# One GpSimd instruction in place of four for the remainder of a weight chunk

## The chip, the cores and the metric

The kernel runs on one core of a Trainium2 chip. The metric is the device time of one execution in microseconds (us); the median of three runs is used. Engines carry the names of the profile: PE is the matrix engine and PEld its weight load, DVE the vector engine, ACT the scalar engine, POOL the GpSimd engine, SP the engine whose queue issues most loads. L333 is line 333 of the kernel.

## The reference

The program is a small network over 512 tokens of width 1024, in float32. It has three blocks one after the other:

```python
# block 1, layer 0: softmax attention with forget gates, 16 heads of 64
u = rms_norm(h, norm_pre[0]);  y = fox_mixer(u, att_w_in, att_b_f, att_w_out)
# block 1, layer 1: a gated linear recurrence, 8 heads of 128
u = rms_norm(h, norm_pre[1]);  y = hgrn2_mixer(u, rec_w_in, lb, rec_out_norm, rec_w_out)
# after each layer
h = h + rms_norm(y, norm_post[layer])
h = h + (p[layer] @ ple_w_proj[layer]) * sigmoid(h @ ple_w_gate[layer])
# block 2: modulation from c, one projection, two attentions, a feed-forward net
mod = silu(c) @ w_ada + b_ada
proj = (rmsnorm(x) * (1 + sc1) + sh1) @ w_in        # attention over the 128 best keys, and stick-breaking attention
x = x + ga1 * rmsnorm((sigmoid(ga) * ya + sigmoid(gb) * yb) @ w_out)
x = x + ga2 * rmsnorm(relu(h @ w_ff1) ** 2 @ w_ff2)
```

Nearly all work is products of the 512 tokens with weight matrices of some 1024 columns.

## The kernel before

**Products in three parts.** A float32 operand is split into a high part in the matmul's own format (fp32r) and a remainder of the same format. A product is then three matmuls (the helper `three`, L350 to L361): high times high, high times remainder, remainder times high. Of the activations, ACT writes the high part `xh` or `yh` and DVE the remainder `xl` or `yl` (L1201, L1194), or DVE writes both.

**Weight chunks.** Weights come in 114 chunks, 110 of them of 512 rows by 512 columns (or 1024 by 256), which lie in the memory as 128 partitions by 2048 values; four chunks are half as large. Each passes through four engines, in the same order for all of them. SP issues the load into `w_raw` (`load`, L262) when the slot is free. ACT copies it to `w_hi` (`high`, L777), at a place in its program that is written out by hand. POOL forms `w_raw - w_hi` and writes it over `w_raw`, where it is called `w_lo` (L333); this is all that POOL does. PE waits for `w_ready`, uses the chunk, and raises `w_free`. There are three slots. A chunk feeds 48 matmuls of 512 columns in most stages.

**Order around the change.** Every engine runs its own instructions in the order in which they are written, and waits on counters that the others raise. PE waits for a chunk as a whole: only the last of POOL's instructions for a chunk raises `w_ready`. SP's queue mixes, in the first 150 us, the chunks with 24 loads of `w_ada` (`load_ada`, L283), which DVE multiplies and adds up (`modulation`, L1368 and L1370) and frees again.

**Stages that the prediction speaks of.** `tv0`, `tv1` and `tv2` begin a layer: DVE adds the gated part to `h` (`add_gated`, L1277 and L1278), normalises rows (`unit_rows`, L1216), and PE transposes them and multiplies by the first two chunks of the layer; PE's first matmul there waits for the remainder of the first 128 tokens (L1201). `rope_tile` (L1520, L1521, L1523) rotates a tile of 128 by 512 on DVE; `choose(q)` (L1561 to L1573) finds the 128 largest of 256, 384 or 512 scores a token, by 16 rounds of MAX8 and MATCH_REPLACE8 with some full-width instructions before and after. Their order on DVE is a copy (L1575), choose(1), four rotations, choose(2), four rotations, choose(3), and then the attention `top`, for whose first scores PE waits (L474).

Of the kernel before, what the change touches and what calls it, by code (L numbers as in the profile page):

```python
# [35 lines left out]
F32 = mybir.dt.float32  # L36
F32R = mybir.dt.float32r
I32 = mybir.dt.int32
ALU = mybir.AluOpType
# [59 lines left out]
def build(nc, a):  # L99
    ctx = ExitStack()  # L100
    with ctx:
# [3 lines left out]
        def sem(name):  # L105
            return ctx.enter_context(nc.semaphore(name))
# [17 lines left out]
        raw, wh, wlo = [], [], []  # L124
# [84 lines left out]
        w_split, w_ready, w_free = sem("w_split"), sem("w_ready"), sem("w_free")  # L209
# [28 lines left out]
        def rows_of_chunk(c):  # L238

            return 2 if c in [BASE[f"mid{l}"][1] + n for l in range(2) for n in range(2)] else 4  # L240
# [86 lines left out]
        @block.gpsimd  # L327
        def _(pool):
            for c in range(CHUNKS):
                s, kn = c % SLOTS, rows_of_chunk(c)  # L330
                pool.wait_ge(w_split, c + 1)
                for k in range(kn):
                    ins = pool.tensor_tensor(wlo[s][:, k, :], raw[s][:, k, :], wh[s][:, k, :].bitcast(F32), ALU.subtract)  # L333
                ins.then_inc(w_ready, 1)

# [2 lines left out]
        def _(pe):  # L340
# [61 lines left out]
            def norm_and_values(name, ready):  # L402

                n0, c, _, _ = BASE[name]
                for t in range(2):
                    turn(n0 + TV_T[t], t, tok["D"], (ready, t + 1))
                for m in range(TT):
                    n = n0 + TV_V[m]
                    pe.wait_ge(*emptied(n0 + TV_T[m] + 1))
                    wait_bank(n)  # L410
                    for ch in range(2):
                        if m == 0:
                            pe.wait_ge(w_ready, c + (ch + 1))
                        for k in range(4):
                            mm = three(bank(n), (c + ch) % SLOTS, k, xh, xl, 4 * ch + k, m, False,
                                       ch == 0 and k == 0, ch == 1 and k == 3)
                        if ch == 0 and m == TT - 1:
                            mm.then_inc(w_free, 1)
                    mm.then_inc(bank_full, 1)
                    if m == TT - 1:  # L420
                        pe.drain().then_inc(w_free, 1)
                    if m < 2:
                        turn(n0 + TV_T[m + 2], m + 2, tok["D"], (ready, m + 3))
# [118 lines left out]
            def out_and_ple(l):  # L542


                groups(f"outa{l}", 1, False, act_h=yh, act_l=yl, ready=split_of("at1") if l else (sg("fox_split"), 0))
                n = BASE[f"pt{l}"][0]
                pe.wait_ge(sg(f"p_in{l}"), 16)
                for k in range(2):
                    wait_bank(n + k)
                    for t in range(TT):  # L550
                        tr = pe.transpose(bank(n + k)[:, t * P:t * P + P], tok_p[:, t, k * P:k * P + P], ident[:, :])
                    tr.then_inc(bank_full, 1)
                if l == 0:
                    n = BASE["modt"][0]
                    wait_bank(n)
                    pe.wait_ge(sg("mod_ready"), 1)
                    pe.transpose(bank(n)[:, 0:P], small[:, :], ident[:, :]).then_inc(bank_full, 1)
                groups(f"outb{l}", 1, False, act_h=yh, act_l=yl)
                n0, c0, _, _ = BASE[f"mid{l}"]
                pe.wait_ge(*emptied(BASE[f"pt{l}"][0] + 1))  # L560
                for half in range(2):
                    group(n0 + 8 * half, c0 + half, False, act_h=p_h, act_l=p_l, chunks=1, kn=2)
                    for t in (2 * half, 2 * half + 1):
                        turn(n0 + MID_T[t], t, h, (sg(f"post{l}"), t + 1))
                groups(f"pg{l}", 2, False, tile_ready=lambda m: emptied(n0 + MID_T[m] + 1))
# [62 lines left out]
            def rope_group(n, c):  # L628

                group(n, c, True)  # L630
                for m in range(4):
                    permuted(n + 4 + m, n + m, perm, ev[:, m, :])

            n, c, _, _ = BASE["qi2"]
            group(n, c, True)
            wait_bank(n + 4)
# [1127 lines left out]
```

## Time and profile before

| | |
|---|---|
| time, median of three runs | 1750.77 us (1750.70, 1750.77, 1754.70) |
| the profiled execution | 1752.57 us, span 1750.8 us from first to last instruction |
| PE busy | 1627.1 us, 93% of the span |
| DVE, ACT, POOL busy | 850.6, 600.8 and 590.2 us |
| chain of work that ended last | PE 80%, DVE 11%, ACT 3%, DMA 2%, POOL 0% |
| granted PE clock | 0.97 of full speed, mean over the span |

The span is what the rows below divide; 1.8 us lie around it. A busy time says how long an engine had work, not that the work was waited for: the chain, followed back from the last instruction, says that.

### The profile page before, as it was taken

The numbers are of one execution on the slowest core, as the hardware profiler recorded it, in microseconds if no ns is written. First come the engines' busy times: TensorE is split into PE (matmuls) and PEld (weight loads), VectorE is DVE, ScalarE is ACT, GpSimd is POOL, SyncE is SP. The second block draws the span as 40 slices with busy tenths as digits, with TensorE's granted clock in tenths as the row PEclk, the third lists the DMA queues.
The fourth block names the chain that finished last, engine by engine and source line by source line (L and its number), as shares of the span: only waits on it lengthen the run. The fifth ranks groups of instructions, "written<-read, shape, count | busy, mean of one in ns | idle before, by whom it ended". The sixth has DMA issues, their size and how long they took to land.

```text
span 1750.8 us, 20255 instructions
## 1 busy us (share of the span) xinstructions
PE 1627.1 (93%) x7865; PEld 1272.2 (73%) x7865; DVE 850.6 (49%) x1574; ACT 600.8 (34%) x1050; POOL 590.2 (34%) x452
## 2 busy tenths in 40 slices
PE   5899999997999799699799998999999799999997
PEld 4788666786888677578686776666678577777776
DVE  3787465235252566653606996523364532222224
ACT  4231466343222122245324234554343321222222
POOL 3445121343344121134332542221144244444441
PEclk9998999999999999899899999999999799999999
DMA  6866110232233110023231231110124132222231
GB/s 237 288 242 215 49 49 25 73 114 79 72 97 96 51 35 25 25 72 133 72 100 62 73 97 55 49 48 25 34 88 132 60 97 96 93 84 90 96 97 73
DMA packets 85280, 157.38 MB, mean 90 GB/s; under 512 B 2704, under 2 KB 20544, under 8 KB 85184
## 3 DMA queue, kind: packets, MB, share of 16 engines
q1 hardware_dynamic: 81184, 146.81, 25.3%
q10 hardware_dynamic: 4000, 9.27, 1.4%
q8 instruction: 63, 1.03, 0.3%
q14 instruction: 33, 0.27, 0.0%
HBM read 153.94 MB, written 2.12 MB: 89 GB/s over the span
## 4 chain that ended last, share of the span: by engine, by line
PE 80%; DVE 11%; ACT 3%; issue 3%; DMA 2%; POOL 0%; SPq 0%; DVEq 0%; ACTq 0%
PE banks L359 10%; PE banks L360 9%; PE banks L361 9%; PE banks L355 9%; PE banks L357 8%; PE banks L356 8%; PE banks L449 3%; PE banks L451 3%; PE banks L450 3%; PE banks L587 2%; PE banks L719 2%; PE banks L474 2%; PE banks L489 2%; PE banks L499 2%; DMA w_raw<-att_w_in_dram 1%
## 5 line engine op out<-in xcount | busy, mean ns | idle before, releaser
L333 POOL TENSOR_TENSOR w_lo<-w_raw,w_hi 128x512 fp32r<-128x512 f32 x448 | 590.0, 1350 | 1130.2 <-ACT w_hi L777 1130.2
L777 ACT ACTIVATE w_hi<-w_raw 128x2048 fp32r<-128x2048 f32 (+1 forms) x114 | 214.5, 1882 | 215.5 <-DMA w_raw<-w_ff_dram 149.3
L355 PE MATMUL banks<-xh,w_hi 128*128 128x512 f32 x672 | 266.4, 396 | 5.8 <-issue 4.0
L356 PE MATMUL banks<-xl,w_hi 128*128 128x512 f32 x672 | 263.8, 393 | 0.0
L357 PE MATMUL banks<-xh,w_lo 128*128 128x512 f32 x672 | 263.8, 393 | 0.0
L359 PE MATMUL banks<-w_hi,xh 128*128 128x512 f32 x384 | 156.0, 406 | 19.7 <-DVE xl L1201 13.5
L359 PE MATMUL banks<-w_hi,yh 128*128 128x512 f32 x384 | 151.6, 395 | 6.6 <-issue 4.2
L355 PEld LDWEIGHTS banks<-xh,w_hi 128*128 128x128 f32 x672 | 127.5, 190 | 39.3 <-issue 11.1
L360 PE MATMUL banks<-w_lo,xh 128*128 128x512 f32 x384 | 153.3, 399 | 0.0
L361 PE MATMUL banks<-w_hi,xl 128*128 128x512 f32 x384 | 152.9, 398 | 0.0
L361 PE MATMUL banks<-w_hi,yl 128*128 128x512 f32 x384 | 149.8, 390 | 0.0
L360 PE MATMUL banks<-w_lo,yh 128*128 128x512 f32 x384 | 149.7, 390 | 0.0
L356 PEld LDWEIGHTS banks<-xl,w_hi 128*128 128x128 f32 x672 | 127.6, 190 | 26.8 <-issue 0.5
L357 PEld LDWEIGHTS banks<-xh,w_lo 128*128 128x128 f32 x672 | 127.4, 190 | 26.9
L785 ACT ACTIVATE ev<-banks 128x512 f32<-128x512 f32 x84 | 50.1, 596 | 257.5 <-PE banks L357 213.1
L449 PE MATMUL banks<-xh,w_hi 128*128 128x512 f32 x256 | 113.6, 444 | 4.9 <-DVE slot_D L1601 2.4
L359 PEld LDWEIGHTS banks<-w_hi,xh 128*128 128x128 f32 x384 | 74.4, 194 | 41.3 <-DVE xl L1201 14.6
L451 PE MATMUL banks<-xh,w_lo 128*128 128x512 f32 x256 | 102.2, 399 | 0.0
L450 PE MATMUL banks<-xl,w_hi 128*128 128x512 f32 x256 | 102.0, 398 | 0.0
L359 PEld LDWEIGHTS banks<-w_hi,yh 128*128 128x128 f32 x384 | 72.1, 188 | 28.7 <-DVE yl L1194 7.4
L1659 DVE TENSOR_TENSOR ev<-ev 128x512 f32<-128x512 f32 x32 | 22.2, 693 | 134.6 <-ACT ev L785 134.6
L361 PEld LDWEIGHTS banks<-w_hi,xl 128*128 128x128 f32 x384 | 74.3, 193 | 16.2
(309 smaller groups left out, 2454.9 us busy)
## 6 DMA issues: line engine op xcount, KB each, us to landing
w_raw<-w_ff_dram SPq DMA_DIRECT2D x32, 1024.0 KB, 5.2
w_raw<-w_in_dram SPq DMA_DIRECT2D x22, 1024.0 KB, 5.1
w_raw<-att_w_in_dram SPq DMA_DIRECT2D x16, 1024.0 KB, 7.7
work_hi<-w_ada_dram SPq DMA_DIRECT2D x16, 1024.0 KB, 7.5
w_raw<-rec_w_in_dram SPq DMA_DIRECT2D x16, 1024.0 KB, 5.5
work_lo<-w_ada_dram SPq DMA_DIRECT2D x8, 1024.0 KB, 6.3
w_raw<-ple_w_gate_dram SPq DMA_DIRECT2D x8, 1024.0 KB, 5.2
w_raw<-att_w_out_dram SPq DMA_DIRECT2D x4, 1024.0 KB, 5.0
```

The lines of the kernel that those rows point to most:

```text
L333: ins = pool.tensor_tensor(wlo[s][:, k, :], raw[s][:, k, :], wh[s][:, k, :].bitcast(F32), ALU.subtract)
L355: pe.matmul(out, w_h, x_h, start=start, stop=False)
L356: pe.matmul(out, w_h, x_l, start=False, stop=False)
L357: return pe.matmul(out, w_l, x_h, start=False, stop=stop)
L359: pe.matmul(out, x_h, w_h, start=start, stop=False)
L360: pe.matmul(out, x_h, w_l, start=False, stop=False)
L361: return pe.matmul(out, x_l, w_h, start=False, stop=stop)
L449: pe.matmul(ps[:, 7, :], w_h, xh[:, k, :], start=k == 0, stop=False)
L450: pe.matmul(ps[:, 7, :], w_h, xl[:, k, :], start=False, stop=False)
L451: mm = pe.matmul(ps[:, 7, :], w_l, xh[:, k, :], start=False, stop=k == 7)
L777: act.activation(wh[s][:, 0:kn, :], raw[s][:, 0:kn, :], ACT.Copy).then_inc(w_split, 1)
L785: act.activation(dst, ps[:, n % 8, :], func, **kw).then_inc(free["A"], 1)
```

## The change

POOL's loop over the four parts of a chunk becomes one instruction over all of them. It reads and writes the same values and raises the same counter.

```diff
             for c in range(CHUNKS):
                 s, kn = c % SLOTS, rows_of_chunk(c)
                 pool.wait_ge(w_split, c + 1)
-                for k in range(kn):
-                    ins = pool.tensor_tensor(wlo[s][:, k, :], raw[s][:, k, :], wh[s][:, k, :].bitcast(F32), ALU.subtract)
-                ins.then_inc(w_ready, 1)
+                pool.tensor_tensor(wlo[s][:, 0:kn, :], raw[s][:, 0:kn, :], wh[s][:, 0:kn, :].bitcast(F32), ALU.subtract).then_inc(w_ready, 1)
```

These are POOL's instructions for the first chunks before the change (`w_lo_51` to `w_lo_53` are the three slots, x4 counts equal instructions in a row):

```order
L333 TENSOR_TENSOR w_lo_51<-w_raw,w_hi 128x512 x4
L333 TENSOR_TENSOR w_lo_52<-w_raw,w_hi 128x512 x4
L333 TENSOR_TENSOR w_lo_53<-w_raw,w_hi 128x512 x4
L333 TENSOR_TENSOR w_lo_51<-w_raw,w_hi 128x512 x4
L333 TENSOR_TENSOR w_lo_52<-w_raw,w_hi 128x512 x4
```

And these are the same chunks after it, with two of the half-size chunks that come later (`ple_w_proj`) at the end:

```order
L332 TENSOR_TENSOR w_lo_51<-w_raw,w_hi 128x2048
L332 TENSOR_TENSOR w_lo_52<-w_raw,w_hi 128x2048
L332 TENSOR_TENSOR w_lo_53<-w_raw,w_hi 128x2048
L332 TENSOR_TENSOR w_lo_51<-w_raw,w_hi 128x2048
L332 TENSOR_TENSOR w_lo_52<-w_raw,w_hi 128x2048
...
L332 TENSOR_TENSOR w_lo_53<-w_raw,w_hi 128x1024
L332 TENSOR_TENSOR w_lo_51<-w_raw,w_hi 128x1024
```

POOL goes from 448 such instructions to 114; nothing moves on the other engines.

## Rows read from the trace of the kernel before

**Rows 1.** The page's costliest groups: POOL's only work.

```profile
L333 POOL TENSOR_TENSOR w_lo<-w_raw,w_hi 128x512 fp32r<-128x512 f32 x448 | 590.0, 1350 | 1130.2 <-ACT w_hi L777 1130.2
```

**Rows 2.** Waits of PE: us in total, times, longest us.

```profile
PE banks L399 <- DVEq L1219: 33.0, 9, 13.9
PE banks L359 <- DVE xl L1201: 13.5, 3, 5.4
...
PE banks L359 <- POOL w_lo L333: 4.6, 1, 4.6
PE banks L474 <- DVE stat L1329: 3.1, 1, 3.1
```

**Rows 3.** Timeline of POOL: start us, us, what, x count [idle before].

```profile
40.05 5.71 POOL L333 TENSOR_TENSOR w_lo<-w_raw,w_hi 128x512 fp32r<-128x512 f32 x4 [12.94 <-ACT w_hi L777]
58.29 6.03 POOL L333 TENSOR_TENSOR w_lo<-w_raw,w_hi 128x512 fp32r<-128x512 f32 x4 [12.54 <-ACT w_hi L777]
...
80.97 5.01 POOL L333 TENSOR_TENSOR w_lo<-w_raw,w_hi 128x512 fp32r<-128x512 f32 x4 [8.47 <-ACT w_hi L777]
```

**Rows 4.** Timeline of tv1: POOL, DVE, and PE's first matmul.

```profile
429.14 5.85 POOL L333 TENSOR_TENSOR w_lo<-w_raw,w_hi 128x512 fp32r<-128x512 f32 x4 [14.86 <-ACT w_hi L777]
...
425.66 0.69 DVE L1278 TENSOR_TENSOR h<-h,ev 128x512 f32<-128x512 f32 x1
...
429.58 1.38 DVE L1277 TENSOR_TENSOR ev<-ev,slot_A 128x512 f32<-128x512 f32 x1 [1.69 <-ACT ev L785]
430.99 1.64 DVE L1278 TENSOR_TENSOR h<-h,ev 128x512 f32<-128x512 f32 x1
432.87 1.29 DVE L1201 TENSOR_TENSOR xl<-banks,xh 128x512 fp32r<-128x512 f32 x2 [0.25 <-DVE h L1278]
...
434.21 0.80 PE L359 MATMUL banks<-w_hi,xh 128*128 128x512 f32 x1 [5.11 <-DVE xl L1201]
```

**Rows 5.** The same place in tv2: POOL, DVE, PE.

```profile
862.47 5.85 POOL L333 TENSOR_TENSOR w_lo<-w_raw,w_hi 128x512 fp32r<-128x512 f32 x4 [15.09 <-ACT w_hi L777]
...
864.33 1.64 DVE L1278 TENSOR_TENSOR h<-h,ev 128x512 f32<-128x512 f32 x1
...
867.55 0.79 PE L359 MATMUL banks<-w_hi,xh 128*128 128x512 f32 x1 [2.99 <-DVE xl L1201]
```

**Rows 6.** Chain of work, 36 to 70 us: start us, us, what.

```profile
44.60 1.45 DVE work_lo L1368
...
56.29 1.93 ACT w_hi L777
...
58.29 6.04 POOL w_lo L333 x4
```

**Rows 7.** Timeline of POOL and DVE before and in choose(1) and the rotations.

```profile
983.75 13.33 POOL L333 TENSOR_TENSOR w_lo<-w_raw,w_hi 128x512 fp32r<-128x512 f32 x8 [10.98 <-ACT w_hi L777]
...
962.94 1.09 DVE L1575 COPY slot_A<-causal_mask 128x128 f32<-128x128 f32 x1
964.07 1.29 DVE L1561 COPY slot_A<-slot_A 128x256 f32<-128x256 f32 x1
965.39 0.43 DVE L1563 MAX8 max<-slot_A 128x8 f32<-128x256 f32 x1
...
997.66 0.69 DVE L1523 TENSOR_TENSOR slot_B<-slot_B,ev 128x512 f32<-128x512 f32 x1
```

**Rows 8.** Timeline at the end of choose(3): POOL, DVE.

```profile
1057.46 6.82 POOL L333 TENSOR_TENSOR w_lo<-w_raw,w_hi 128x512 fp32r<-128x512 f32 x4 [12.21 <-ACT w_hi L777]
...
1057.91 1.38 DVE L1567 TENSOR_SCALAR slot_A<-slot_A,max 128x512 f32<-128x512 f32 x1
...
1064.87 0.43 DVE L1573 TENSOR_SCALAR slot_A<-slot_A 128x512 f32<-128x512 f32 x1
```

**Rows 9.** Timeline of the attention `top`: DVE, and PE's use of its result.

```profile
1083.03 2.50 DVE L1338 TENSOR_SCALAR ev<-ev,stat 128x128 f32<-128x128 f32 x2
...
1088.34 0.44 PE L489 MATMUL banks<-ident,ev 128*128 128x128 f32 x2
```

## The prediction

> **What bounds the kernel now.** Three views, in this order. The costliest groups say what POOL does: 448 subtractions, 590 us in all, and 1130 us of waiting for ACT's copy, so POOL is seldom the late one [rows 1]. The waits of PE say whether PE feels POOL: it waited for it once, 4.6 us, in the first 70 us; the waits that stand above it are for DVE, at the head of a layer [rows 2]. PE is busy 93% of the span, so a POOL that is faster by itself can bring 4.6 us at most. The third view, the timeline, shows what the other two hide: POOL and DVE delay each other. The same four subtractions take 5.01 us at 80.97 us and 6.03 at 58.29 [rows 3], and DVE's L1278 takes 0.69 us with POOL idle and 1.64 with POOL at work [rows 4]. That exchange is what the change alters, so the prediction is about where DVE waits.
>
> **How long one subtraction keeps DVE out.** In tv1 POOL begins at 429.14 and DVE's L1277 at 429.58. L1277 has the size of L1278, so I take 0.69 us of its 1.38 as its own and it began in fact at 430.27: 1.13 us after POOL's start. L1278 is issued at 430.99 and ends at 432.63, so it began at 431.94, 0.98 us after L1277 ended [rows 4]. DVE and POOL alternate, one instruction each. A subtraction of 512 columns keeps DVE out for 0.98 us when it was already queued, 0.15 more counted from its start. Not every DVE instruction is hit: L1201, which reads PSUM and one buffer, takes 1.29 us for two inside POOL's burst [rows 4], and MAX8 0.43 [rows 7].
>
> **What is removed and what is added.** 334 instructions go. Alone, one in the four is spaced by 5.01 / 4 = 1.25 us, of which 0.98 keep DVE out and 0.27 do not [rows 3, 4]. The trace has no subtraction of 2048 columns. From above: four times 1.13 = 4.5 us of keeping DVE out and a length of 5.0 us, if nothing is saved but the seams. From below: if the 0.15 us at the start is spent again inside each 0.98, 4 x 0.83 + 0.3 = 3.6 us, and a length of 3.8. I take the value between that the row of alternation gives: 4 x 0.98 + 0.15 = 4.07 us from POOL's start, and a length of 4 x 0.98 + 0.27 = 4.2 us. I also take it that DVE is kept out for the whole instruction, as it is now for the whole of 512 columns.
>
> On this the Trainium skill (SBUF — State Buffer, section on its two separate sides) says that a DVE instruction with two SBUF inputs and a GpSimd instruction that reads SBUF exclude each other, and that whoever comes first has the shared ports until its instruction ends; the rows of alternation agree for 512 columns, and no run here shows it for 2048. It speaks against this change: the seams at which DVE now slips in are gone. The same skill (GPSIMD Engine Reference, section on elementwise performance) has 4497 ns for such an instruction of 2048 float32 columns; with it the sum below would be about +4.7 us in place of +3.2.
>
> **The sum, place by place.**
> - *Start.* PE waits 4.6 us for chunk 3, whose subtraction takes 6.04 us from 58.29, disturbed by DVE [rows 2, 6]. One instruction that started first isn't disturbed: 4.2 us, 1.8 earlier. Its load waits in SP's queue for DVE's L1368, which ends at 46.05 behind the burst of 40.05 [rows 3, 6]. There POOL is first held by a DVE instruction until about 40.9, then keeps DVE out to 40.9 + 3.9 = 44.8; three tiny instructions and 0.5 us for L1368 follow, about 45.8: 0.2 earlier. Together **-2.0 us**. PE runs from there without a wait of size, so it passes on.
> - *tv1.* POOL begins at 429.14, 0.44 us before L1277. L1277 can begin at 433.21 and L1278 ends at 433.21 + 0.69 + 0.03 + 0.69 = 434.62 in place of 432.63. L1201 is next on DVE, and PE waits for that alone [rows 4]. **+2.0 us.** ACT is not in it: its copies for this place are done.
> - *tv2.* The same: 862.47 + 4.07 + 1.41 = 867.95 in place of 864.33 + 1.64 = 865.97 [rows 5]. **+2.0 us.**
> - *choose and the rotations.* Here DVE is the bound, and PE waits 3.1 us for it at the end [rows 2]. Two bursts of POOL follow each other without a pause here. L1575 now waits for one subtraction and L1561 for the next [rows 7]; then each would wait for a whole chunk, 2 x (3.92 - 0.98) = 5.9 us late in all. The rotations then meet the bursts of 983.75: eight instructions of 0.69 that alternate with eight subtractions over 13.33 us [rows 7]. A DVE that is 5.9 us late is still in choose(1) then, mostly in MAX8, which isn't hit, and meets the two long instructions at choose(1)'s end only; I work out that it finishes the rotations about 3 us late. Its last meeting is at 1057.46. The long instruction ends at 1061.53; now L1567 waits from 1057.91 and L1573 starts at 1064.87, 6.96 us, of which three waits of some 0.95 (L1567 1.38 against 0.43 for L1573 of its kind) make 2.8 [rows 8]. Alone that is 4.1 us, and the instruction before L1567, 0.5 us, now also falls behind POOL if DVE is late: 1061.5 + 0.5 + 4.1 = 1066.1. **+1.2 us**, whatever the lateness before, as long as it is under some 4 us.
> - *At nothing.* The feed-forward net: its DVE work reads PSUM or falls outside the bursts. The attention `top`: two instructions L1338 now take 2.50 us from 1083.03; they would end near 1081.69 + 4.07 + 0.6 = 1086.4, and PE uses them at 1088.34 [rows 9]; without these 1.9 us it would cost up to 0.9 us, and as much in the stage's other bursts. The `w_ada` sums, the recurrence's scans and the merge: DVE waits once for 4 us where it waited four times for about 1, and PE is not waiting there.
>
> Sum: -2.0 + 2.0 + 2.0 + 1.2 = **+3.2 us**. With the lower hold it is -2.7 + 3.0 + 0.7 = +1.0, with the upper -1.0 + 4.9 + 1.7 = +5.6. The profiled execution took 1752.57 us (span 1750.8) and would take 1755.8; the median of the three runs lies 1.8 lower, so **1754.0 us**. A measurement here can tell 0.3%, 5.3 us: the likeliest verdict is no change, on the slow side.
>
> **Rivals.**
> - *A, slower: DVE doesn't win back its lateness in choose.* The place is 962 to 1065 us. If the rotations still meet the bursts, or the long hold is 4.5 us or more, the 5.9 us reach PE. Sum -2.0 + 4.0 + 5.9 = +7.9, 1758.7 us. It decides from a lateness of about 4 us at choose(3)'s end. For it: DVE is without slack there. Against it: eight waits of 0.95 us vanish from the rotations.
> - *B, no hold: DVE gets in between inside a long instruction*, as it does now between the short ones. Then tv1, tv2 and choose stay, and the start gives up to its -2.0: 1748.8 us. For it: the trace only shows 512 columns. Against it: inside 512 columns DVE never gets in.
> - *C, faster: fewer exchanges.* The two lose much to each other now: POOL's mean is 1.35 us against 1.25 alone, 45 us over 448 instructions [rows 1, 3], and DVE waits 0.95 for each such meeting, up to four in a burst; if most long instructions are met once and late, the head of the layers and choose together win 6 us or more: 1744 us. Against it: tv1 and tv2 have POOL start half a us before DVE, the worst place.
> - *D: the change does nothing that counts*: the one wait of PE stays, for the load and not for POOL ends it. 1750.8 us. Against it: the chain goes through all four subtractions there [rows 6].
>
> **Chances and range.** My sum between +1.0 and +5.3: 0.45; the same sum beyond +5.3, towards the upper hold: 0.10; A 0.25; B 0.10; C 0.05; D 0.05. Faster by over 0.3%: C and the tail of B, 0.06. Slower by over 0.3%: A and the upper hold, 0.35. Within: 0.59. The range takes in B's end and A's: 1749 to 1759.5 us; the likeliest case by itself spans 1751.8 to 1756.4.
>
> **What the profile after would show.** POOL's 2048 columns near 4.2 us, at times near 4.9 when a DVE instruction is ahead of it. PE's wait for POOL before 64 us down from 4.6 to about 2.6. L1277 at the head of tv1 and tv2 about 4.3 us long (0.69 now alone), and PE's wait for L1201 there 2 us longer each. L1575 and L1561 each near 4 us, the rotations near 0.69. If L1277 stays near 1.4, B holds; if PE waits 9 us before `top`, A does. The prediction is wrong if the long instruction takes 5 us or more, or if its start against DVE moves: ACT's copy sets it, and half a us decides who is first.

## The result, and the profile of the changed kernel

The change makes the kernel slower: 1759.37 us in the median of seven runs (1757.67 to 1763.82), beside 1751.58 us for the kernel before (seven runs, 1750.70 to 1754.70). The ratio is 1.0042, with a 95% interval of 1.0031 to 1.0054, so about +7.4 us. The time lies at the upper edge of the forecast range, 5.4 us above the forecast, and more than 0.3% above before, where the likeliest verdict was no change (a chance of 0.59, against 0.35 for slower). The profiled execution took 1761.42 us with a span of 1759.6 us; the one of before, 1752.57 and 1750.8.

Lines of the changed kernel are two lower than before's: L1275 and L1276 are the multiply and the add of `add_gated`, L1199 writes `xl`, L1518 to L1521 rotate, L1559 to L1571 are `choose`.

POOL's group on the page answers to [rows 1] (busy us, mean ns; then its idle time and what ended it):

```profile
L332 POOL TENSOR_TENSOR w_lo<-w_raw,w_hi 128x2048 fp32r<-128x2048 f32 (+1 forms) x114 | 520.4, 4569 | 1208.1 <-ACT w_hi L775 1207.8
```

POOL does the same work in 70 us less, and PE is served by it at the start only. The waits of PE answer to [rows 2] (total, times, longest, us):

```profile
PE banks L397 <- DVEq L1217: 32.9, 9, 13.9
PE banks L357 <- DVE xl L1199: 18.0, 3, 7.1
...
PE banks L472 <- DVE stat L1327: 8.6, 1, 8.6
...
PE banks L357 <- POOL w_lo L332: 3.7, 2, 3.4
```

The wait for POOL fell by 0.9 us. The two waits for DVE rose by 4.5 and 5.5 us. Together that is +9.1 us, and the spans lie 8.8 us apart with PE's busy time unchanged (1627.1 us before, 1626.9 now): all the loss is in stretches where PE waits for DVE, an engine whose program was not touched.

The head of tv1, in timelines of POOL, DVE and PE (start us, us, what, in brackets the idle time before it), answers to [rows 4]:

```profile
427.38 4.50 POOL L332 TENSOR_TENSOR w_lo<-w_raw,w_hi 128x2048 fp32r<-128x2048 f32 x1 [15.68 <-ACT w_hi L775]
...
427.82 4.61 DVE L1275 TENSOR_TENSOR ev<-ev,slot_A 128x512 f32<-128x512 f32 x1 [1.69 <-ACT ev L783]
432.46 0.69 DVE L1276 TENSOR_TENSOR h<-h,ev 128x512 f32<-128x512 f32 x1
433.40 1.29 DVE L1199 TENSOR_TENSOR xl<-banks,xh 128x512 fp32r<-128x512 f32 x2 [0.24 <-DVE h L1276]
...
434.74 0.79 PE L357 MATMUL banks<-w_hi,xh 128*128 128x512 f32 x1 [7.10 <-DVE xl L1199]
```

The multiply shows as 4.61 us long. Of that 0.69 is its own work, the time that the add behind it takes, so it began at 427.82 + 4.61 - 0.69 = 431.74: 4.36 us after POOL, when POOL's instruction was as good as over (431.88). From the multiply's issue to PE's first matmul it is now 434.74 - 427.82 = 6.92 us, before it was 434.21 - 429.58 = 4.63 [rows 4]: 2.3 us lost. At tv2 the same rows, which answer to [rows 5], show it again (DVE, then PE, whose gap was 2.99 us):

```profile
864.58 4.62 DVE L1275 TENSOR_TENSOR ev<-ev,slot_A 128x512 f32<-128x512 f32 x1 [0.43 <-ACT ev L783]
...
871.51 0.79 PE L357 MATMUL banks<-w_hi,xh 128*128 128x512 f32 x1 [5.28 <-DVE xl L1199]
```

The choose stage answers to [rows 7, 8]. POOL first, then DVE's last weighted sum before the copies, the end of choose(1), the last rotation with the one before it, the first cast at the end of choose(3), and PE's first matmul of the attention `top`:

```profile
967.27 4.61 POOL L332 TENSOR_TENSOR w_lo<-w_raw,w_hi 128x2048 fp32r<-128x2048 f32 x1 [14.85 <-ACT w_hi L775]
...
988.04 9.21 POOL L332 TENSOR_TENSOR w_lo<-w_raw,w_hi 128x2048 fp32r<-128x2048 f32 x2 [8.92 <-ACT w_hi L775]
...
1039.47 5.06 POOL L332 TENSOR_TENSOR w_lo<-w_raw,w_hi 128x2048 fp32r<-128x2048 f32 x1 [16.50 <-ACT w_hi L775]
...
1061.77 4.61 POOL L332 TENSOR_TENSOR w_lo<-w_raw,w_hi 128x2048 fp32r<-128x2048 f32 x1 [9.25 <-ACT w_hi L775]
...
967.28 5.15 DVE L1541 SCALAR_TENSOR_TENSOR slot_A<-slot_B,stat,slot_A 128x512 f32<-128x512 f32 x1
...
988.39 4.41 DVE L1564 TENSOR_SCALAR slot_A<-slot_A,max 128x256 f32<-128x256 f32 x1
992.83 4.58 DVE L1565 TENSOR_SCALAR slot_A<-slot_A,max 128x256 f32<-128x256 f32 x1
...
1037.81 0.69 DVE L1519 TENSOR_TENSOR ev<-ev,slot_D 128x512 f32<-128x512 f32 x1
...
1039.98 5.10 DVE L1519 TENSOR_TENSOR ev<-ev,slot_D 128x512 f32<-128x512 f32 x1
...
1069.91 0.49 DVE L1564 TENSOR_SCALAR slot_A<-slot_A,max 128x512 f32<-128x512 f32 x1
...
1075.66 1.65 PE L472 MATMUL banks<-slot_B 64*128 64x384 f32 x4 [8.60 <-DVE stat L1327]
```

Read the two rows of L1519 together: the same instruction takes 0.69 us, and 5.10 us half a microsecond after POOL has begun at 1039.47. Before, the rotations were over when this burst came, as these rows of the kernel before show (POOL; DVE's end of the last rotation and the first cast at the end of choose(3); PE):

```profile
1035.17 10.08 POOL L333 TENSOR_TENSOR w_lo<-w_raw,w_hi 128x512 fp32r<-128x512 f32 x8 [15.65 <-ACT w_hi L777]
...
1032.59 0.69 DVE L1523 TENSOR_TENSOR slot_B<-slot_B,ev 128x512 f32<-128x512 f32 x1
...
1057.39 0.49 DVE L1566 TENSOR_SCALAR slot_A<-slot_A,max 128x512 f32<-128x512 f32 x1
...
1065.90 0.92 PE L474 MATMUL banks<-slot_B 64*128 64x384 f32 x4 [3.14 <-DVE stat L1329]
```

PE's gap grows from 3.14 to 8.60 us.

At the start, which answers to [rows 3, 6], one row of POOL and one of PE:

```profile
59.35 4.51 POOL L332 TENSOR_TENSOR w_lo<-w_raw,w_hi 128x2048 fp32r<-128x2048 f32 x1 [13.28 <-ACT w_hi L775]
...
63.92 0.50 PE L357 MATMUL banks<-w_hi,xh 128*128 128x512 f32 x1 [3.43 <-POOL w_lo L332]
```

POOL begins 1.06 us later than before, and PE goes on 0.45 us earlier (63.92 in place of 64.37). Of the 1.06 us, 0.74 stood already at the first burst (40.79 in place of 40.05). PE was granted 0.91 of full speed from 56 to 76 us, where it had 0.83. At the lower of the clock's two levels, 1.2 GHz (granted 0.50 from 64 to 70 us before), PE's matmuls of 512 columns follow each other every 0.43 us, at the upper, 2.4 GHz, every 0.23. Behind the gap they do so every 0.43 us until about 70.5 us in the kernel before, and from about 65 until 68.4 us now. So the start gains by a shorter gap and by a shorter stretch at the lower clock.

### The profile page after: what moved, and what is told of

The parts are those of the page before. It is cut to its first block, busy times and chain, and to the rows that moved or that the text cites. A ratio compares the mean times of both kernels' runs of the same rounds, so it can differ in the third digit from the quotient of the medians.

```text
span 1759.6 us, 19921 instructions
## 1 busy us (share of the span) xinstructions
PE 1626.9 (92%) x7865; PEld 1271.7 (72%) x7865; DVE 883.6 (50%) x1574; ACT 601.4 (34%) x1050; POOL 520.6 (30%) x118
## 4 chain that ended last, share of the span: by engine, by line
PE 57%; DVE 14%; PEld 14%; issue 7%; ACT 4%; DMA 2%; PEldq 1%; POOL 1%; POOLq 0%; DVEq 0%; SPq 0%; ACTq 0%
PE banks L357 6%; PE banks L359 6%; PE banks L358 6%; PE banks L353 5%; PE banks L354 5%; PE banks L355 5%; PE banks L447 3%; PEld banks L353 3%; PE banks L449 3%; PEld banks L354 3%; PE banks L448 3%; PEld banks L355 3%; PE banks L585 2%; PE banks L717 2%; PEld banks L357 2%
## 5 line engine op out<-in xcount | busy, mean ns | idle before, releaser
L332 POOL TENSOR_TENSOR w_lo<-w_raw,w_hi 128x2048 fp32r<-128x2048 f32 (+1 forms) x114 | 520.4, 4569 | 1208.1 <-ACT w_hi L775 1207.8
L1668 DVE TENSOR_TENSOR slot_B<-slot_B,banks 128x512 f32<-128x512 f32 x52 | 35.8, 688 | 101.4 <-PE banks L359 101.4
```

The lines of the kernel that those rows point to most:

```text
L332: pool.tensor_tensor(wlo[s][:, 0:kn, :], raw[s][:, 0:kn, :], wh[s][:, 0:kn, :].bitcast(F32), ALU.subtract).then_inc(w_ready, 1)
```

## Experiments

**Theory T**: a POOL instruction keeps DVE's instructions on the memory out for its whole length, so a long one costs as much as its length wherever DVE meets it ahead of a wait of PE: tv1, tv2 and the choose stage. **Rivals.** R1: the remainder comes later, or the clock is lower, wherever the instruction is long, and DVE is not the cause. R2: the heads are the cause, and the choose stage only carries their lateness on. R3: what is lost goes with the length of one instruction.

All kernels change POOL's loop alone, so their line numbers lie some lines off those of before; the tiles' names say which instruction a row is. `rows` is how many parts of 512 columns one instruction takes; chunk 27 is the second of tv1, 53 the second of tv2, 57 to 67 are those of the choose stage. The common edit:

```diff
-                for k in range(kn):
-                    ins = pool.tensor_tensor(wlo[s][:, k, :], raw[s][:, k, :], wh[s][:, k, :].bitcast(F32), ALU.subtract)
+                rows = ...
+                for k in range(0, kn, rows):
+                    ks = slice(k, min(k + rows, kn))
+                    ins = pool.tensor_tensor(wlo[s][:, ks, :], raw[s][:, ks, :], wh[s][:, ks, :].bitcast(F32), ALU.subtract)
```

What was measured; the time of before is that of the same chip (26 or 28 runs; 7 for the change, 11 for the last three). The last three columns are totals of the waits of PE in one profiled execution: for `xl` (tv0, tv1 and tv2), before `top`, and for POOL (all but at most 0.3 us of it at the fourth chunk).

| kernel | us, median | before | ratio, 95% interval | `xl` | `top` | POOL |
|---|---|---|---|---|---|---|
| before | | | 1 | 13.5 | 3.1 | 4.6 |
| the change | 1759.37 | 1751.58 | 1.0042, 1.0031 to 1.0054 | 18.0 | 8.6 | 3.7 |
| e1_two | 1754.90 | 1752.41 | 1.0022, 1.0012 to 1.0031 | 17.9 | 7.2 | 3.5 |
| e2_four_at_heads | 1750.98 | 1752.41 | 0.9989, 0.9979 to 0.9998 | 13.0 | 3.1 | 3.5 |
| e3_long_tv | 1755.40 | 1752.41 | 1.0019, 1.0011 to 1.0028 | 17.3 | 3.1 | 4.7 |
| e4_long_choose | 1758.98 | 1752.41 | 1.0034, 1.0021 to 1.0047 | 13.7 | 8.6 | 4.6 |
| e5_wait_tv | 1751.83 | 1752.21 | 0.9998, 0.9989 to 1.0007 | 9.7 | 8.6 | 3.5 |
| e6_wait_65 | 1754.69 | 1752.21 | 1.0020, 1.0011 to 1.0029 | 18.3 | 4.9 | 3.4 |
| e7_long_start | 1750.68 | 1752.21 | 0.9991, 0.9982 to 1.0000 | 13.4 | 3.1 | 3.4 |
| e8_best | 1746.88 | 1752.21 | 0.9972, 0.9960 to 0.9983 | 10.6 | 0.4 | 3.6 |
| e9_after_norm | 1741.51 | 1751.74 | 0.9946, 0.9933 to 0.9959 | 10.5 | 0.3 | 3.5 |
| e10_norm_four | 1740.81 | 1751.74 | 0.9941, 0.9928 to 0.9954 | 10.3 | 0.3 | 4.0 |
| e11_waits_only | 1743.03 | 1751.74 | 0.9953, 0.9941 to 0.9964 | 10.9 | 0.3 | 4.6 |

**e2_four_at_heads**: where is the loss?

```diff
+                rows = 1 if c in (27, 53) or 57 <= c <= 67 else 4
```

> Long instructions everywhere except at the second chunk of tv1 and of tv2 and at the eleven chunks of the choose stage, which have four of 512 columns again. Theory T: the loss sits at these places alone and the start keeps its gain, so the time is 1.8 us below before, about 1749.8 us (1749 to 1751). Rival R1 (the remainder comes later for PE, or the clock is lower, wherever the instruction is long): 101 of 114 chunks are still long, so the time stays near that of the change, 1757 to 1759 us.

Some 1.9 us faster than before (ratio 0.9989, interval 0.4 to 3.7 us), as T has it. 101 of the 114 chunks are still long, and the loss is gone: R1 falls, and the whole price sits in 13 chunks.

**e3_long_tv, e4_long_choose, e7_long_start**: the three places one at a time.

```diff
+                rows = 4 if c in (27, 53) else 1        # e3
+                rows = 4 if 57 <= c <= 67 else 1        # e4
+                rows = 4 if c < 12 else 1               # e7
```

> The long instruction at two chunks only, the second of tv1 and the second of tv2; four of 512 columns everywhere else. Theory T: each head loses 2.3 us at once and some 0.3 us more in the half-clock stretch behind it, 4.6 to 5.3 us in all, about 1756.5 us. Rival R2 (a late head also makes DVE late in the choose stage, and that is where most is lost): 1758 to 1760 us, with a gap of PE before the attention of the top part that is longer than before's by several us. Rival R1: two chunks of 114 change nothing, 1751.6 us.

> The long instruction at the eleven chunks of the choose stage only. Theory T: DVE is held at the ends of the rounds and at the last rotation and is 5.4 us later at the attention of the top part, with up to 0.8 us more from the half-clock stretch behind it; the time is 1756 to 1758 us. Rival R2, that the loss in the choose stage is only what the late heads of tv1 and tv2 set off: they are not late here, and the time is 1751 to 1752 us. My forecast of the choose term as it stood: 1752.8 us.

> The long instruction at the first 12 chunks only, four of 512 columns elsewhere. Theory T: POOL's bursts of the start are 4.5 us where they were 6.0, the gap of PE in which it waits for the remainder is shorter, and the half-clock stretch behind it ends sooner: 1.8 us below before, about 1749.8 us. Rival: the gain of the start was the later load of the chunk (it came 1 us later in the profile of the change) and not the instruction: no change, 1751.6 us.

e3: ratio 1.0019, about +3.3 us with an interval of 1.9 to 4.9. From the multiply to PE's matmul tv1 takes 437.45 - 430.52 = 6.93 us, as in the change, and the gap of PE at tv2 is 5.28 us again; before `top` PE waits 3.1 us as in the kernel before. The 4.6 us of the two heads are inside the interval and above its middle; the executions lie between 1752.57 and 1757.82, which settles the size no better. R1, which has no change here, falls, and so does R2: late heads leave the choose stage as it was.

e4: ratio 1.0034, +6.0 us, interval 3.7 to 8.2, with both heads as before. The rows of DVE (the last of the weighted sums, the last rotation, the next copy) and of PE:

```profile
960.83 7.58 DVE L1545 SCALAR_TENSOR_TENSOR slot_A<-slot_B,stat,slot_A 128x384 f32<-128x384 f32 x4
968.56 0.23 DVE L1577 COPY slot_A<-causal_mask 128x128 f32<-128x128 f32 x1
...
1035.99 5.09 DVE L1523 TENSOR_TENSOR ev<-ev,slot_D 128x512 f32<-128x512 f32 x1
...
1071.65 1.65 PE L476 MATMUL banks<-slot_B 64*128 64x384 f32 x4 [8.59 <-DVE stat L1331]
```

The gap before `top` is 8.59 us, to 0.01 us that of the change. The loss of the choose stage is its own, and the forecast's +1.2 us for it is refuted where nothing else was changed. The first row holds the first meeting: the last of its four instructions was issued at 963.27, 0.01 us after POOL had begun (963.26), and ended with the row at 968.41.

e7: ratio 0.9991, about -1.6 us, interval -3.2 to 0.0, at the price that T names. The POOL instruction of chunk 3 begins at 59.24 there, as late as in the change, so e7 alone does not part the instruction from the load; e3 does, which has four short ones there, begins at 59.44 and keeps PE's wait of 4.7 us. The parts add up: -1.6 + 3.3 + 6.0 = +7.7 us, and the change measured +7.4.

**e1_two**: one cut in the middle.

```diff
+                rows = 2
```

> The remainder of every chunk in two instructions of 1024 columns. Theory T: DVE gets in only between two POOL instructions, so a cast or copy of DVE that meets a burst is held by about 2.2 us (half of the 4.36 us that tv1's multiply was held in the profile of the change), but at tv1 both instructions of DVE, the multiply and the add, then meet one each, so about 2 us are lost there, as with the long instruction; the time is 1753 to 1758 us, the multiply and the add of tv1 both at about 2.3 us. Rival R3, the loss is in proportion to the length of the instruction: half of the change's +7.5 us, about 1755 us, with one held instruction at each head. Rival R1, the loss comes from the remainder being ready later for PE, not from DVE: POOL's waits of PE grow, the order of DVE's instructions doesn't matter, about 1755 us. The time alone hardly tells them apart; the rows at tv1 do.

POOL, DVE and PE's first matmul at tv1:

```profile
427.41 5.09 POOL L335 TENSOR_TENSOR w_lo<-w_raw,w_hi 128x1024 fp32r<-128x1024 f32 x2 [15.41 <-ACT w_hi L779]
...
427.85 2.45 DVE L1279 TENSOR_TENSOR ev<-ev,slot_A 128x512 f32<-128x512 f32 x1 [1.69 <-ACT ev L787]
430.33 2.71 DVE L1280 TENSOR_TENSOR h<-h,ev 128x512 f32<-128x512 f32 x1
...
434.64 0.79 PE L361 MATMUL banks<-w_hi,xh 128*128 128x512 f32 x1 [7.27 <-DVE xl L1203]
```

Both instructions of DVE are held, each by one half. The multiply began at 427.85 + 2.45 - 0.69 = 429.61, 2.20 us after POOL, and from the multiply to PE it takes 434.64 - 427.85 = 6.79 us, 2.16 more than before and 0.13 less than with one long instruction. At the heads R3 falls: half the length costs them as much, because a second instruction of DVE pays for the second half. In all the kernel is at +3.9 us, which is R3's number (1754.90 against its 1755) and inside T's range as well, so the time alone decides nothing. The profiled executions show where the difference from the change lies: the span is 6.9 us shorter (1752.7 against 1759.6), of which 2.2 are idle time of PE, 1.4 of these before `top`, where PE waits 7.2 us, and 4.7 are busy time (1622.2 against 1626.9) at a mean granted clock of 0.972 in place of 0.967. So most of it is PE's clock; why the clock was higher is not shown.

**e5_wait_tv**: the long instruction kept, the meeting taken away by order.

```diff
+                if c in (27, 53):
+                    pool.wait_ge(sg("pg0_h" if c == 27 else "pg1_h"), 8)
+                rows = 4
```

> Long instructions everywhere, as in the change, but at the second chunk of tv1 and of tv2 POOL waits until DVE has finished the multiply and the add of that stage. Theory T: the multiply and the add both take 0.69 us, which gives back the 2.3 us that the change lost at each head and the 1.6 us that the kernel before lost there, so some 4 us at each head, 8 in all: about 1751 to 1752 us, where the change has 1759.4. Rival R1 (the remainder is too late for PE): the wait makes it later still, by some 5 us at each head, and the time is above the change's, 1760 us or more, with PE waiting for POOL there.

Ratio 0.9998: the change's loss is paid back, though not at the places where it arose: PE's waits for `xl` fall below those of before (9.7 us against 13.5), and the 8.6 us before `top` stay. DVE, POOL and PE at tv1:

```profile
428.31 0.69 DVE L1281 TENSOR_TENSOR ev<-ev,slot_A 128x512 f32<-128x512 f32 x1 [1.69 <-ACT ev L789]
429.04 0.69 DVE L1282 TENSOR_TENSOR h<-h,ev 128x512 f32<-128x512 f32 x1
...
430.03 4.55 POOL L337 TENSOR_TENSOR w_lo<-w_raw,w_hi 128x2048 fp32r<-128x2048 f32 x1 [17.86 <-DVEq L1284]
...
431.32 0.79 PE L363 MATMUL banks<-w_hi,xh 128*128 128x512 f32 x1 [2.62 <-DVE xl L1205]
```

From the multiply to PE 3.01 us, against 6.92 in the change and 4.63 before. POOL starts 1.3 us before PE's first matmul here and is still in time, since the first matmuls of the head belong to the chunk before: PE's longest wait for a remainder outside the start is 0.3 us, so R1's other half, the late remainder, falls too.

**e6_wait_65**: the same for the last rotation.

```diff
+                if c == 65:
+                    pool.wait_ge(ev_free, BASE["qka2"][2] + 12)
+                rows = 4
```

> Long instructions everywhere, and at one chunk of the choose stage POOL waits until DVE's last rotation is done, so that this rotation no longer meets the long instruction. Theory T: the rotation falls from 5.10 to 0.69 us, DVE is 4.4 us less late behind it; since a later burst then falls elsewhere in the rounds, 2 to 4.4 us of it reach the end: 1755 to 1757.5 us. Rival R2 (the lateness is that of the heads and is carried along): 1759.4 us, as the change. If the POOL burst behind it then meets the casts at the last round's end, the gain is spent there and the time is also the change's; the rows of DVE in that stretch show which.

Ratio 1.0020, +3.5 us, 3.9 less than the change. The rows of DVE (the last rotation, the first cast at the end of the last round) and of PE:

```profile
1035.44 0.69 DVE L1525 TENSOR_TENSOR ev<-ev,slot_D 128x512 f32<-128x512 f32 x1
...
1060.97 1.09 DVE L1570 TENSOR_SCALAR slot_A<-slot_A,max 128x512 f32<-128x512 f32 x1
...
1067.32 1.65 PE L478 MATMUL banks<-slot_B 64*128 64x384 f32 x4 [4.86 <-DVE stat L1333]
```

The last rotation takes 0.69 us, and PE's gap before `top` is 4.86 us in place of 8.60. So the meeting of the last rotation, 4.4 us in the rows of the change, is worth 3.7 us at PE, and is the larger part of what the choose stage lost; 0.6 us went to the cast, which now meets the burst behind.

**e8_best, e9_after_norm, e10_norm_four, e11_waits_only**: order at all the places, with long and short instructions.

```diff
+                if c in (27, 53):
+                    pool.wait_ge(sg("pg0_h" if c == 27 else "pg1_h"), 8)
+                if c == 67:
+                    pool.wait_ge(sg("top_max"), 1)      # e8; sg("top_norm"), 2 in e9, e10 and e11
+                rows = 1 if 57 <= c <= 66 else 4        # e8 and e9; up to 67 in e10; rows = 1 in e11
```

> Long instructions except at ten chunks of the choose stage, where there are four of 512 columns; the waits for DVE at the second chunks of tv1 and tv2, and one before the last chunk of the choose stage for the end of DVE's third round. Theory T: the start's -1.8 us, the heads' -1.6 us each, and the two held casts at the end of the last round that the kernel before paid (+2.8 us): about 1743.7 us, ratio 0.9955. Rival R1: late remainders make PE wait for POOL at the three waits, and the time is at or above before's.

Ratio 0.9972, -4.9 us: faster than before, and 3 us less so than expected. The rows of DVE and PE show where the rest stayed; the first two normalisations of `top` came 1 us after POOL's start at 1056.39:

```profile
1057.40 3.78 DVE L1344 TENSOR_SCALAR ev<-ev,stat 128x128 f32<-128x128 f32 x2
...
1061.04 0.69 PE L495 MATMUL banks<-ident,ev 128*128 128x128 f32 x2 [3.61 <-DVE ev L1344]
```

My wait had moved the long instruction from one meeting to the next. The next three put it behind that one.

> As the kernel e8_best, but before the last chunk of the choose stage POOL waits for DVE's first two normalisations of the top attention (they stood at 1057.40 us there and took 3.78 us together) and not only for the row maximum ahead of them. Theory T: the two take some 0.4 us together, the gap of PE of 3.61 us behind them shrinks to about 0.3 us, and the time is some 3 us below that of e8_best, 8 us below before: ratio about 0.9953. If the long instruction then holds the next block's normalisations and PE needs them at once, the wait only moves there and the time is that of e8_best, ratio 0.997. If PE needs the remainder of that chunk earlier than I read it (the chunk's columns are some 10 us away), PE waits for POOL.

> As e9_after_norm, with the last chunk of the choose stage in four instructions of 512 columns too. Theory T: the normalisations of the next block are held by at most 1.2 us in place of some 3 to 4; if PE waited for them in e9_after_norm, this one is faster by that, otherwise both are the same within 0.5 us; ratio 0.995.

> The three waits of e9_after_norm with four instructions of 512 columns everywhere, as in the kernel before: what the order alone is worth. Theory T: the multiply and the add at each head fall from 1.38 and 1.64 us to 0.69 us each, 1.6 us at each head, and the two casts and what follows at the end of the last round are no longer held, some 2.8 us: 6 us below before, ratio 0.9966; the 1.8 us of the start are not there. Rival: the short instructions cost the heads nothing that the clock does not take back, ratio 1.000.

e9 is at 0.9946, e10 at 0.9941. In e10 the two normalisations take 0.48 us and PE's gaps there are 0.30 and 0.31 us (PE, then DVE):

```profile
1056.46 0.92 PE L480 MATMUL banks<-slot_B 64*128 64x384 f32 x4 [0.30 <-DVE stat L1335]
1057.68 0.52 PE L495 MATMUL banks<-ident,ev 128*128 128x128 f32 x2 [0.31 <-DVE ev L1344]
...
1057.34 0.48 DVE L1344 TENSOR_SCALAR ev<-ev,stat 128x128 f32<-128x128 f32 x2
```

e10 has the lowest median of the study, 1740.81 us; its executions overlap with those of e9, so its last four short instructions are not shown to be worth anything. e11 is the one to learn from: three waits and not one long instruction, ratio 0.9953, -8.2 us. Its executions (1742.10 to 1744.36) and those of e10 (1739.86 to 1741.83) do not overlap, so the longer instructions add some 2 us where they are harmless, about what the start gains in e7 (1.6 us). The three waits with long instructions everywhere were not run. e11 gave 2 us more than expected. Part of it is the clock: the span is 9.2 us shorter than before's, 4.5 of which are idle time of PE, and 4.7 are busy time (1622.4 us against 1627.1). These are stretches of 30 us from about PE's first matmul of `top` on, before, in the change and in e11 (PE busy, granted clock, DMA share, GB/s):

```profile
1065.00:1095.00 30.00, 28.42 (x155) 0.94 0.12 36
...
1075.00:1105.00 30.00, 29.24 (x153) 0.88 0.12 36
...
1059.00:1089.00 30.00, 28.85 (x163) 1.00 0.12 36
```

After a gap of 8.6 us PE runs its next stretch at 0.88 of full speed, after one of 3.1 at 0.94, after gaps of 0.3 at full speed. In 30 us 0.06 is some 1.8 us of work at full speed. So a wait at such a place costs more than its own length, though not all of it lasts: PE's first matmul of `top` is 9.8 us later in the change than before (1075.66 against 1065.90 us), and the spans end 8.8 us apart.

## Why the prediction went as it did

The measured 1759.37 us lie inside the stated range, by 0.1 us, and that is owed to the end of the range that was kept for rival A: the sum by itself ended at 1756.4. Its terms for the heads and the start held, and its term for the choose stage did not.

- **DVE is kept out for the whole instruction**: right, and the reason that B fell. Shown by the multiply at tv1 and tv2 in the change, by e1's two halves, and by e5, which takes the meeting away and gets the time back. The Trainium skill (SBUF — State Buffer, section on its two separate sides) states this lock for whole instructions; the 4.36 us at 2048 columns, which no run of before could show, agree with it.
- **The length and the hold**: off by little. The length was set at 4.2 us and is 4.50 to 4.61 where no DVE instruction stands ahead; behind one it reached 5 us (5.06 at 1039.47), for which 4.9 was named. The hold was set at 4.07 and is 4.36. The forecast added up holds of 0.98 us, those of instructions that were already queued; counted from POOL's start the hold is 1.13 us at 512 columns [rows 4], 2.20 at 1024 (e1) and 4.36 at 2048, so it goes with the columns and has next to no fixed part. With the measured length and hold the sum is some +4.4 us (an estimate: 0.3 us less gained at the start, 0.3 more lost at each of the three other places), which is short of the measured +7.4 too: the hold is not the step that failed. The Trainium skill has 4497 ns for an elementwise add of this size (GPSIMD Engine Reference, section on elementwise performance), and the 4.50 us at tv1 agree with it.
- **The start, -2.0 us**: -1.8 in the profile (at tv1 the multiply is issued at 427.82 in place of 429.58), -1.6 in e7. The number is right, the way to it is not: the step had the chunk's load 0.2 us earlier, but from the first burst to chunk 3's it took 18.56 us in place of 18.24, so it came 0.3 later, and PE's wait for POOL is 3.4 us where I named 2.6. What was missing came from the stretch at the lower clock that ended sooner, which was no term of the sum.
- **tv1 and tv2, +2.0 us each**: +2.3 each, right but for the size of the hold.
- **At nothing**: the merge, the `w_ada` sums and the scans show no added wait of PE in the change, whose waits for `xl`, before `top` and for POOL already make up the difference of the spans; e2, which has long instructions in all of these places, confirms it.
- **The choose term, +1.2 us "whatever the lateness before"**: this is the step that failed. It measured +5.5 us (8.60 against 3.14 us before `top`), alone (e4) as well as in the change. Its parts were mostly right: the rotations at 1000 us were free of waits, DVE was about 3.8 us late behind them (its next copy at 1008.78 in place of 1000.67, less the 4.3 us by which PE's program was late there) where I had worked out 3 (though the first hold fell on the last weighted sum and the ends of choose(1), and the copies L1573 and L1559, which I had named for it, took 0.23 and 0.29 us), and the casts at the end of the last round were not held, which won back 2.8 us. What I left out is a meeting that the kernel before did not have. I looked at the burst of 1057.46 as DVE's last meeting, since the burst of 1035.17 stood behind the last rotation. But that one starts when ACT's copy is done and came 4.3 us later, as PE did, and a DVE that is 3.8 us later still brings its last rotation into it: +4.4 us. 3.8 + 4.4 - 2.8 = 5.4. With that DVE reached the casts at 1069.91 in place of 1057.39, 8.2 us late when PE's 4.3 are taken off, so the term's own condition, a lateness under some 4 us, was broken. e6 removes that meeting and gets 3.7 us back. A lateness has to be carried through every later burst, those that were harmless before too.
- **Rival A** came true in its place and nearly its price (5.9 us named, 5.5 measured), and through "the rotations still meet the bursts", but by one rotation and another burst than I meant; its time of 1758.7 us is within 0.7 of the measured one. That the price fits so well is luck: A's 5.9 us were two first meetings that nothing wins back, the measured ones are made of the three parts above. C fell: fewer meetings, but the long ones stood ahead of waits of PE. D fell too: e7 shows the start's gain.
- **The lower clock behind a longer gap** was nowhere in the sum; by the granted clock of the 30 us behind the gap before `top` (1.00, 0.94 and 0.88 behind gaps of 0.3, 3.1 and 8.6 us) it takes up to 1.8 us more in the change than before, an estimate.

## What to carry to other kernels

Where two engines exclude each other, the seams between short instructions are what lets the other one in: merging them saves the seams (here 5.01 us became 4.5) and makes the other engine wait a whole instruction, which counts at each place where that engine is waited for. Look for the meetings first, and take them away by order: three waits on counters that existed already were worth more (-8.2 us) than either form of the instruction, and behind them the long form was worth its 2 us too, where it was kept out of the choose stage. When a delay is followed through a stage, compare it with every burst that is timed by another engine, and move a burst only when you know what stands at its new place (e8).

## What was unexpected of the hardware

- Of DVE's instructions not only the wide ones wait. In e5 an instruction of 128x2 values (L1289) issued at 431.18 behind POOL's start took 3.42 us where it takes 0.15 free of POOL, and at the start of the change a copy of 128x16 values took 4.36 us. MAX8 and MATCH_REPLACE8 of 512 columns kept their 0.69 to 0.70 and 0.68 us inside POOL's instruction of 1061.77.
- Some 0.2 us decide who is first, and with it 4.4 us. In the kernel before, POOL's burst began 0.18 us after DVE's last weighted sum and was itself held, its first instruction taking 1.73 us; in the change POOL began 0.01 us ahead of it (967.27 and 967.28), and the sum took 5.15 us. In every profiled kernel with instructions of 1024 or 2048 columns at that place POOL was ahead by such a hair (at most 0.01 us), in every one with four short ones it came 0.16 to 0.19 us behind; the cause is open.
